# Angle tables of a state-space scan made on GpSimd instead of VectorE, behind each stored block of u

## The chip, the cores and the metric

The kernel runs on one core of one Trainium2 chip. The metric is the device time of one execution in microseconds (us). It is a whole two-layer model in fp32: 4096 tokens, width 1024.

## The reference, cut to what matters

Layer 0 mixes tokens with a diagonal complex state-space model (S5). `u` is the normalised input times `w_in`; each of 64 groups has 64 complex states whose factor per token is `mag * exp(i * li * dt)`:

```python
u = (h @ w_in).astype(f32)
dt = jnp.exp(log_dt.astype(f32))[:, None]
mag = jnp.exp(lr * dt)
ab_re = mag * jnp.cos(li * dt)
ab_im = mag * jnp.sin(li * dt)
...
A_re, A_im, S_re, S_im = lax.associative_scan(
    _complex_affine_combine, (a_re, a_im, bu_re, bu_im), axis=1)
```

Then come a gated linear unit, a mixture of experts, and a second layer with a short convolution and another mixture of experts. The change touches the first stage of layer 0 alone.

## The kernel before

The program is a row of stages, each a block of five engine programs that joins at its end: `ssm_front`, `ssm_scan`, `project`, `moe`, and the same kind again for layer 1. `ssm_front` spans about the first 497 us; `ssm_scan` begins when all engines of the front are through.

**The front stage.** It makes the coefficients of the scan, then for 32 tiles of 128 tokens (i in 0 to 15, s in 0 and 1) it normalises x (VectorE, `norm`, L500 to L504: a sum of squares at L486, a scaling at L494, the added shift at L498), transposes (TensorE, L658), splits the result in a high part (ScalarE, L711) and a low part (VectorE, L508), multiplies by `w_in` in three passes (TensorE, `product`, L139 to L141) and copies the product to a stage buffer (ScalarE, `evacuate`, L719). Four tiles are a block of u. There are two stage buffers.

**GpSimd's program** (L370 to L411). Once the coefficients stand (`t_done`) it makes 32 powers of the complex factor by doubling: six instructions each for widths 1, 2, 4, 8, 16, that is 64 to 1024 columns (L393 to L398). Every instruction is waited for before the next (`Chain`). Then for each of the 8 blocks n of u it waits for the block (`blk_ready`), issues its store (L406), works one chunk of the modulation's partial sums (`later.run`, `PartialSums.run`: eight times a multiplication L215, an addition L217 and the next load L193, then a store L225), waits until the block has landed and signals the buffer free (`stage_free`, L409). ScalarE's `evacuate` of block n + 2 waits for that signal. `CHUNKS` gives one chunk to each block, two to the fourth, none to the last; a second chunk runs behind the signal and waits for the store of the first.

**The angle tables.** The scan turns its states by `exp(i * angle * t)`. The table is the product of a coarse one (16 entries a group) and a fine one (8 entries). Their making is `unit` (renormalise), `squared` and `doubled` on tiles of 64 groups (L513 to L533), in all 95 instructions, dealt over the first six tiles in `rotations` (L560). Then 16 tables of four groups, each in two halves (cosine and sine), are `rot_half` (L548 to L558): three instructions on 128x512 elements, dealt over the 26 later tiles by `halves` (L325). All of this runs on VectorE behind `norm` of the tile. SyncE stores each half to DRAM (`rot_store`, L355 to L358) between its loads of x. `radius` (L535) makes the modulus that goes with the angles and needs the powers; it runs at the third tile.

VectorE's loop over tiles is written out (`each`, L618); TensorE's and ScalarE's are counted loops (`pairs`).

Of the kernel before, what the change touches and what calls it, by code (L numbers as in the profile page):

```python
# [27 lines left out]
ALU = mybir.AluOpType  # L28
# [3 lines left out]
P = 128  # L32
# [39 lines left out]
def pairs(eng, n, body):  # L72

    body(0, True, False)
    with eng.Fori(1, n - 1) as i:
        body(i, False, False)
    body(n - 1, False, True)


def each(n, body):  # L80
    for i in range(n):
        body(i, i == 0, i == n - 1)
# [93 lines left out]
class PartialSums:  # L176
# [14 lines left out]
    def load(self, pool, n):  # L191
        s = n % self.SLOTS
        pool.dma_start(self.buf[s][:], self.w[n // KD][n % KD]).then_inc(self.ld[s], 16)  # L193
# [51 lines left out]
def ssm_front(core, ident, x, norm_g, w_in, lam_re, lam_im, log_dt, b_re, b_im, c_re, c_im, d_skip, tab, u_dram, rot_dram, cond,  # L245
# [9 lines left out]
    BLK, QUARTERS, LANES = 4, 4, 32  # L255
# [7 lines left out]
    t_step, rows_ready, lam_tp, lam_out = (core.sem(f"t_{n}") for n in ("dve_step", "rows_ready", "lam_turned", "lam_out"))  # L263
    c_tp, to_act, to_dve, t_done = (core.sem(f"t_{n}") for n in ("c_turned", "for_act", "from_act", "coefficients"))
    sw, skip_ld, p_step = core.sem("t_clear_step"), core.sem("t_skip_loaded"), core.sem("t_power_step")
    powers, rot_step, rot_ready, rot_st = core.sem("t_powers"), core.sem("t_rot_step"), core.sem("t_rot_ready"), core.sem("t_rot_stored", 2)
    c_ld, b_ld, cond_ready = core.sem("mod_c_loaded"), core.sem("mod_b_loaded"), core.sem("mod_cond")
    m_ld, m_row, m_row_out, m_mm = core.sem("mod_w_loaded", KD), core.sem("mod_row"), core.sem("mod_row_out"), core.sem("mod_spread")
    gain_ld, shift_out = core.sem("a_gain_loaded"), core.sem("a_shift_out")
# [8 lines left out]
    with ExitStack() as ctx:  # L278
# [41 lines left out]
            n, k = q // 4, 2 * (q % 4)  # L320
            return w[:, k:k + 2, n * HALF:(n + 1) * HALF]

        ROT_FIRST = 6

        def halves(i, s):  # L325

            slots, k = NT - ROT_FIRST, 2 * i + s - ROT_FIRST
            if k < 0:
                return []
            return [(j // 2, j % 2) for j in range(2 * NB * k // slots, 2 * NB * (k + 1) // slots)]  # L330

        block = ctx.enter_context(nc.Block())

        @block.sync
        def _(sp):
            for h in range(2):
                hs = slice(h * S, h * S + S)
                sp.dma_start(X[hs], (b_re, b_im)[h][0].rearrange("g p c -> p g c")).then_inc(x_half, 16)
            for h in range(2):
                sp.dma_start(lam[0:S, h, :], lam_re[0]).then_inc(t_ld, 16)  # L340
                sp.dma_start(lam[S:P, h, :], lam_im[0]).then_inc(t_ld, 16)
                sp.dma_start(crow[:, 0, :, h, :], (c_re, c_im)[h][0].rearrange("(a g) c p -> (g c) a p", g=8)).then_inc(rows_ld, 16)
            sp.dma_start(dt_b[:], log_dt.broadcast_to([P, G])).then_inc(t_ld, 16)
            for k in range(KD):
                sp.dma_start(ada[k][:].rearrange("p q n -> p (q n)"), ada_view[k][:, 0:2 * D]).then_inc(m_ld[k], 16)
                if k == 5:
                    for s in range(2):
                        sp.dma_start(xb[s][:], x_view[s]).then_inc(x_ld[s], 16)
            for q in range(KD):
                sp.dma_start(piece(w_raw, q), piece(w_in[0].rearrange("(k p) n -> p k n", p=P), q)).then_inc(w_ld[q], 16)  # L350
            def load(i, s):
                sp.wait_ge(hn_ready[s], i)
                sp.dma_start(xb[s][:], x_view[2 * i + s]).then_inc(x_ld[s], 16)

            def rot_store(i, s):  # L355
                for n, h in halves(i, s):
                    sp.wait_ge(rot_ready, 2 * n + h + 1)
                    sp.dma_start(rot_dram[n][:, h, :], rot[:, h, :]).then_inc(rot_st[h], 16)  # L358

            load(1, 0)  # L360
            load(1, 1)
            for i in range(NT // 2):
                for s in range(2):
                    if i + 2 < NT // 2:
                        load(i + 2, s)
                    rot_store(i, s)
            for h in range(2):
                sp.wait_ge(rot_st[h], 16 * NB)

        @block.gpsimd  # L370
        def _(pool):
# [10 lines left out]
            pool.wait_ge(t_done, 1)  # L382
            pool.wait_ge(m_mm, QUARTERS)
            c = Chain(pool, p_step)
            tt = pool.tensor_tensor
            m = 1
            while m < L:
                sr, si = tab.pr[:, :, 1:m + 1], tab.pi[:, :, 1:m + 1]
# [15 lines left out]
            for n in range(NT // BLK):  # L404
                pool.wait_ge(blk_ready, BLK * n + BLK)
                pool.dma_start(u_view[n ^ 1], stage[:, n % 2, :, :]).then_inc(blk_stored[n % 2], 16)  # L406
                later.run(pool, CHUNKS[n], CHUNKS[n] + (CHUNKS[n + 1] > CHUNKS[n]))
                pool.wait_ge(blk_stored[n % 2], 16 * (n // 2) + 16)
                pool.sem_inc(stage_free, 1)  # L409
                later.run(pool, CHUNKS[n] + 1, CHUNKS[n + 1])  # L410
            later.finish(pool)  # L411

        @block.vector
        def _(dve):
# [95 lines left out]

            r = Chain(dve, rot_step)

            def unit():  # L513
                r(tt(square[:], spin[:], spin[:], ALU.mult))
                r(tt(norm_of[:], square[:, 0, :], square[:, 1, :], ALU.add))
                r(ts(norm_of[:], norm_of[:], -0.5, 1.5, ALU.mult, ALU.add))
                r(tt(spin[:], spin[:], norm_of[:].unsqueeze(1).broadcast_to([P, 2, G]), ALU.mult))

            def squared():
                r(tt(square[:], spin[:], spin[:], ALU.mult))  # L520
                r(stt(out=spin[:, 1, :], in0=spin[:, 0, :], scalar=2.0, in1=spin[:, 1, :], op0=ALU.mult, op1=ALU.mult))
                r(tt(spin[:, 0, :], square[:, 0, :], square[:, 1, :], ALU.subtract))

            def doubled(powers_of, m):
                (sr, si), (dr, di) = ([powers_of[:, h, :, f:f + m] for h in range(2)] for f in (0, m))
                zr, zi = (spin[:, h, :].unsqueeze(2).broadcast_to([P, G, m]) for h in range(2))
                a, b = (rot[:, h, 0:G * m].rearrange("p (g m) -> p g m", m=m) for h in range(2))
                r(tt(dr, sr, zr, ALU.mult))
                r(tt(a, si, zi, ALU.mult))
                r(tt(di, sr, zi, ALU.mult))  # L530
                r(tt(b, si, zr, ALU.mult))
                r(tt(dr, dr, a, ALU.subtract))
                r(tt(di, di, b, ALU.add))  # L533

            def radius():  # L535
                for _ in range(5):
                    r(tt(tab.rad[:], tab.rad[:], tab.rad[:], ALU.mult))
# [6 lines left out]
                r(tt(square[:, 0, :], square[:, 0, :], norm_of[:], ALU.mult))  # L544
                r(tt(square[:, 0, :], square[:, 0, :], tab.rad[:], ALU.add))
                r(ts(tab.rad[:], square[:, 0, :], 0.5, None, ALU.mult))

            def rot_half(n, h):  # L548
                gs = slice(n * BG, n * BG + BG)
                a = [coarse[:, k, gs, :].unsqueeze(3).broadcast_to([P, BG, COARSE, FINE]) for k in range(2)]  # L550
                b = [fine[:, k, gs, :].unsqueeze(2).broadcast_to([P, BG, COARSE, FINE]) for k in range(2)]
                out, term = (o.rearrange("p (g a b) -> p g a b", g=BG, b=FINE) for o in (rot[:, h, :], rot_term[:]))
                if n:
                    dve.wait_ge(rot_st[h], 16 * n)
                r(tt(out, a[0], b[h], ALU.mult))
                r(tt(term, a[1], b[1 - h], ALU.mult))
                r(tt(out, out, term, ALU.add if h else ALU.subtract))
                dve.sem_inc(rot_ready, 1)  # L558

            def rotations(i, s):  # L560
                k = 2 * i + s
                if k == 0:
                    for table in (fine, coarse):
                        r(dve.memset(table[:, 0, :, 0:1], 1.0))
                        r(dve.memset(table[:, 1, :, 0:1], 0.0))
                    unit()
                    for _ in range(3):
                        squared()
                if k == 1:
                    squared()  # L570
                    squared()
                    unit()
                    doubled(fine, 1)
                if k == 2:
                    radius()
                if k == 3:
                    for m in (2, 4):
                        squared()
                        doubled(fine, m)
                if k == 4:  # L580
                    squared()
                    unit()
                    for m in (1, 2):
                        doubled(coarse, m)
                        squared()
                if k == 5:
                    doubled(coarse, 4)
                    squared()
                    unit()
                    doubled(coarse, 8)  # L590
                for n, h in halves(i, s):
                    rot_half(n, h)

            c = Chain(dve, step)
            sum_of_squares(c, 0, 0)
# [15 lines left out]
            def body(i, first, last):  # L611
                for s in range(2):
                    if not (last and s == 1):
                        low(*at(i, s, 1))
                    if not last:
                        norm(*at(i, s, 2))
                    rotations(i, s)
            each(NT // 2, body)  # L618

        @block.tensor  # L620
        def _(pe):
# [2026 lines left out]
```

## Time and profile before

| | us |
|---|---|
| median of three runs | 6446.02 (6437.92 to 6448.84) |
| the profiled execution | 6445.59 |
| its span, first to last instruction | 6443.9 |
| TensorE busy | 6022.0 (93%) |
| VectorE busy | 3449.8 (54%) |
| ScalarE busy | 1965.4 (30%) |
| GpSimd busy | 1731.3 (27%) |

Times are counted from the first instruction of the profiled execution. A row of the timeline shows start, duration, engine, line, operation, output and inputs, and in brackets how long the engine had been idle ahead of it and what ended that. "q" behind an engine's name means its sequencer, that is a signal or a wait rather than arithmetic.

### The profile page before, as it was taken

The numbers are of one execution on the slowest core, as the hardware profiler recorded it, in microseconds if no ns is written. First come the engines' busy times: TensorE is split into PE (matmuls) and PEld (weight loads), VectorE is DVE, ScalarE is ACT, GpSimd is POOL, SyncE is SP. The second block draws the span as 40 slices with busy tenths as digits, with TensorE's granted clock in tenths as the row PEclk, the third lists the DMA queues.
The fourth block names the chain that finished last, engine by engine and source line by source line (L and its number), as shares of the span: only waits on it lengthen the run. The fifth ranks groups of instructions, "written<-read, shape, count | busy, mean of one in ns | idle before, by whom it ended". The sixth has DMA issues, their size and how long they took to land. (4 is left out here: it accounts for less than half of the span.)

```text
span 6443.9 us, 84531 instructions
## 1 busy us (share of the span) xinstructions
PE 6022.0 (93%) x28942; PEld 4915.6 (76%) x28943; DVE 3449.8 (54%) x5035; ACT 1965.4 (30%) x3100; POOL 1731.3 (27%) x1491
## 2 busy tenths in 40 slices
PE   6996979999979999999979999999996999999993
PEld 4875658888758888888868888887885888888882
DVE  7876855554465545555534322223776454556554
ACT  1212432222243434434335200000113342444434
POOL 4684527860012222223210000000000222222222
PEclk8997989999989999999989999999998999999996
DMA  4444554432256766767645534443444665777766
GB/s 152 151 153 132 175 176 164 146 138 80 74 170 201 218 176 202 216 195 215 184 129 201 188 146 166 166 156 120 154 157 148 178 195 163 215 215 241 218 190 250
DMA packets 523522, 1114.28 MB, mean 173 GB/s; under 512 B 39741, under 2 KB 117661, under 8 KB 522345
## 3 DMA queue, kind: packets, MB, share of 16 engines
q1 hardware_dynamic: 411392, 821.84, 36.9%
q0 software_dynamic: 77520, 272.55, 16.5%
q10 hardware_dynamic: 34458, 17.88, 0.9%
q8 instruction: 94, 1.54, 0.1%
q14 instruction: 58, 0.48, 0.0%
HBM read 841.47 MB, written 270.16 MB: 173 GB/s over the span
## 5 line engine op out<-in xcount | busy, mean ns | idle before, releaser
L2100 DVE SCALAR_TENSOR_TENSOR m_o<-m_pO,m_weight_of,m_gate 128x512 f32<-128x512 f32 x320 | 238.2, 748 | 723.0 <-PE m_pO L1848 430.4
L2067 DVE TENSOR_TENSOR m_w_lo<-m_w_raw,m_w_hi 128x1024 fp32r<-128x1024 f32 x512 | 596.8, 1218 | 0.1
L139 PE MATMUL m_pA<-m_w_lo,m_xT_hi 128*128 128x512 f32 x1280 | 516.6, 404 | 6.5 <-DVE m_xT_lo L2078 6.5
L1756 POOL COPY m_gather_now<-m_gather_of 128x1 int32 (+1 forms) x164 | 183.3, 1118 | 1261.5 <-DMA x<-m_o,m_scatter_now 916.9
L1844 PE MATMUL m_pO<-m_w_lo,m_hT_hi 128*128 128x512 f32 x1280 | 512.8, 401 | 0.5 <-ACT m_hT_hi L1908 0.5
L1891 ACT ACTIVATE m_w_hi<-m_w_raw 128x1024 fp32r<-128x1024 f32 x512 | 505.3, 1053 | 0.0
L141 PE MATMUL m_pA<-m_w_hi,m_xT_hi 128*128 128x512 f32 x1280 | 502.4, 393 | 0.0
L140 PE MATMUL m_pA<-m_w_hi,m_xT_lo 128*128 128x512 f32 x1280 | 499.8, 390 | 0.0
L1844 PE MATMUL m_pO<-m_w_hi,m_hT_hi 128*128 128x512 f32 x1280 | 498.9, 390 | 0.0
L139 PE MATMUL m_pB<-m_w_lo,m_xT_hi 128*128 128x512 f32 x1280 | 498.1, 389 | 0.0
L141 PE MATMUL m_pB<-m_w_hi,m_xT_hi 128*128 128x512 f32 x1280 | 498.0, 389 | 0.0
L140 PE MATMUL m_pB<-m_w_hi,m_xT_lo 128*128 128x512 f32 x1280 | 497.9, 389 | 0.0
L1903 ACT ACTIVATE m_xT_hi<-m_pX 128x512 fp32r<-128x512 f32 x320 | 191.5, 599 | 1002.9 <-PE m_pB L141 994.2
L139 PE MATMUL glu_pM<-glu_w_lo,glu_sT_hi 128*128 128x512 f32 x1024 | 409.0, 399 | 1.7 <-DVE glu_w_lo L1434 1.7
L140 PE MATMUL glu_pM<-glu_w_hi,glu_sT_lo 128*128 128x512 f32 x1024 | 400.8, 391 | 0.0
L141 PE MATMUL glu_pM<-glu_w_hi,glu_sT_hi 128*128 128x512 f32 x1024 | 400.0, 391 | 0.0
L2073 DVE TENSOR_TENSOR m_w_lo<-m_w_raw,m_w_hi 128x1024 fp32r<-128x1024 f32 x256 | 306.5, 1219 | 75.9 <-issue 66.0
L1848 PE MATMUL m_pO<-m_w_hi,m_hT_lo 128*128 128x512 f32 x1280 | 342.1, 389 | 0.0
L2078 DVE TENSOR_TENSOR m_xT_lo<-m_pX,m_xT_hi 128x512 fp32r<-128x512 f32 x320 | 220.2, 689 | 203.7 <-ACT m_xT_hi L1903 203.7
L1759 POOL DMA_INDIRECT m_rows<-hn,m_gather_now x164 | 276.8, 1688 | 141.6 <-POOL m_gather_now L1756 133.6
L1897 ACT ACTIVATE m_w_hi<-m_w_raw 128x1024 fp32r<-128x1024 f32 x256 | 256.5, 1051 | 190.4 <-PE m_pO L1848 188.3
L2468 POOL DMA_DIRECT2D zT<-conv_z x62 | 33.6, 541 | 1033.5 <-DVE conv_z L2511 1029.5
(494 smaller groups left out, 13581.2 us busy)
## 6 DMA issues: line engine op xcount, KB each, us to landing
m_w_raw<-in_moe_w_dram SPq DMA_DIRECT2D x384, 1024.0 KB, 8.3
conv_x_hi<-hT_hi SPq DMA_DIRECT2D x24, 2048.0 KB, 8.6
conv_x_lo<-hT_lo SPq DMA_DIRECT2D x24, 2048.0 KB, 13.2
glu_ada<-in_ada_w_dram POOLq DMA_DIRECT2D x96, 256.0 KB
a_x<-in_x_dram SPq DMA_DIRECT2D x32, 512.0 KB, 3.6
a_ada<-in_ada_w_dram POOLq DMA_DIRECT2D x64, 256.0 KB, 3.3
u<-a_stage POOLq DMA_DIRECT2D x8, 2048.0 KB, 13.4
s_u<-u SPq DMA_DIRECT2D x64, 256.0 KB, 6.1
```

The lines of the kernel that those rows point to most:

```text
L139: pe.matmul(out, lh, rl, start=start, stop=False)
L140: pe.matmul(out, ll, rh, start=False, stop=False)
L141: return pe.matmul(out, lh, rh, start=False, stop=stop)
L1759: pool.indirect_dma_start(xg[:], None, hn_dram, bass.IndirectOffsetOnAxis(ap=gx[:, 0:1], axis=0)) \
L1844: pe.matmul(pO[:, n, :], hT_hi[:, k, :], w[:, n, k, :], start=k == 0 and w is w2_low, stop=False)
L1848: last = pe.matmul(pO[:, n, :], hT_lo[:, k, :], w2_high[:, n, k, :], start=False, stop=k == KF - 1)
L1891: act.activation(W13[s][2][:, m, k:k + 2, :], W13[s][0][:, m, k:k + 2, :], ACT.Copy).then_inc(w13_hi, 1)
L1897: act.activation(w2_high[:, n, k:k + 2, :], w2_raw[:, n, k:k + 2, :], ACT.Copy).then_inc(w2_hi, 1)
L2067: tt(W13[s][1][:, m, k:k + 2, :], W13[s][0][:, m, k:k + 2, :], W13[s][2][:, m, k:k + 2, :].bitcast(F32), ALU.subtract).then_inc(w13_lo, 1)
L2073: tt(w2_low[:, n, k:k + 2, :], w2_raw[:, n, k:k + 2, :], w2_high[:, n, k:k + 2, :].bitcast(F32), ALU.subtract).then_inc(w2_lo, 1)
L2078: tt(xT_lo[:, 4 * q:4 * q + 4, :], pX[:, 4 * q:4 * q + 4, :], xT_hi[:, 4 * q:4 * q + 4, :].bitcast(F32), ALU.subtract).then_inc(xt_lo, 1)
L2100: dve.scalar_tensor_tensor(out=ob[:, n, :], in0=pO[:, n, :], scalar=wslot[:, bass.ds(tile_, 1)], in1=gate2[:, n, :], op0=ALU.mult, op1=ALU ...
```

## The change

All of the angle tables is made on GpSimd. The chain of `unit`, `squared` and `doubled` stands ahead of GpSimd's powers, in one piece; `squared` takes four instructions there in place of three. Behind each block of u, after its chunks of the sums, GpSimd makes four halves and issues their stores itself; ahead of the end it waits for the last of them. VectorE keeps `radius`, behind its last tile, and its tile loop becomes a counted one. SyncE keeps the loads of x alone.

```diff
         @block.sync
-            load(1, 0)
-            load(1, 1)
-            for i in range(NT // 2):
-                for s in range(2):
-                    if i + 2 < NT // 2:
-                        load(i + 2, s)
-                    rot_store(i, s)
-            for h in range(2):
-                sp.wait_ge(rot_st[h], 16 * NB)
+            for i in range(1, NT // 2):
+                load(i, 0)
+                load(i, 1)
 ...
         @block.gpsimd
             c = Chain(pool, p_step)
-            tt = pool.tensor_tensor
+            tt, ts = pool.tensor_tensor, pool.tensor_scalar
+            def unit():
+                c(tt(square[:], spin[:], spin[:], ALU.mult))
+                c(tt(norm_of[:], square[:, 0, :], square[:, 1, :], ALU.add))
+                c(ts(norm_of[:], norm_of[:], -0.5, 1.5, ALU.mult, ALU.add))
+                c(tt(spin[:], spin[:], norm_of[:].unsqueeze(1).broadcast_to([P, 2, G]), ALU.mult))
+            def squared():
+                c(tt(square[:], spin[:], spin[:], ALU.mult))
+                c(tt(norm_of[:], spin[:, 0, :], spin[:, 1, :], ALU.mult))
+                c(tt(spin[:, 0, :], square[:, 0, :], square[:, 1, :], ALU.subtract))
+                c(tt(spin[:, 1, :], norm_of[:], norm_of[:], ALU.add))
+            def doubled(table, m):
+                ...
+                c(tt(dr, sr, zr, ALU.mult))
+                c(tt(a, si, zi, ALU.mult))
+                c(tt(di, sr, zi, ALU.mult))
+                c(tt(b, si, zr, ALU.mult))
+                c(tt(dr, dr, a, ALU.subtract))
+                c(tt(di, di, b, ALU.add))
+            for table in (fine, coarse):
+                c(pool.memset(table[:, 0, :, 0:1], 1.0))
+                c(pool.memset(table[:, 1, :, 0:1], 0.0))
+            unit()
+            for _ in range(5):
+                squared()
+            unit()
+            for m in (1, 2, 4):
+                doubled(fine, m)
+                squared()
+            unit()
+            for m in (1, 2, 4):
+                doubled(coarse, m)
+                squared()
+            unit()
+            doubled(coarse, 8)
+            def rot_half(n, h):
+                ...
+                if n:
+                    pool.wait_ge(rot_st[h], 16 * n)
+                c(tt(out, a[0], b[h], ALU.mult))
+                c(tt(term, a[1], b[1 - h], ALU.mult))
+                c(tt(out, out, term, ALU.add if h else ALU.subtract))
+                pool.dma_start(rot_dram[n][:, h, :], rot[:, h, :]).then_inc(rot_st[h], 16)
 ...
                 pool.wait_ge(blk_stored[n % 2], 16 * (n // 2) + 16)
                 pool.sem_inc(stage_free, 1)
                 later.run(pool, CHUNKS[n] + 1, CHUNKS[n + 1])
+                for b in range(n * NB * BLK // NT, (n + 1) * NB * BLK // NT):
+                    rot_half(b, 0)
+                    rot_half(b, 1)
             later.finish(pool)
+            for h in range(2):
+                pool.wait_ge(rot_st[h], 16 * NB)
 ...
         @block.vector
-            def rotations(i, s):
-                ...
                     if not last:
                         norm(*at(i, s, 2))
-                    rotations(i, s)
-            each(NT // 2, body)
+            pairs(dve, NT // 2, body)
+            radius()
```

## Rows read from the trace of the kernel before

**Rows 1.** The page's totals: busy us, share of the span, instructions.

```profile
PE 6022.0 (93%) x28942; PEld 4915.6 (76%) x28943; DVE 3449.8 (54%) x5035; ACT 1965.4 (30%) x3100; POOL 1731.3 (27%) x1491
```

**Rows 2.** Busy time by stretch; then PE's clock, DMA share, GB/s.

```profile
285.00:332.00 47.00, 47.00 (x225) 39.26 (x225) 39.82 (x43) 9.87 (x21) 40.17 (x32) 1.00 0.52 163
...
380.00:432.00 52.00, 44.65 (x197) 36.90 (x196) 37.41 (x39) 8.04 (x17) 46.59 (x37) 0.90 0.48 151
```

**Rows 3.** Waits, 60 to 470: us in total, times, longest.

```profile
POOL u L406 <- ACTq L723: 73.3, 4, 31.2
...
PE a_pT L658 <- DVE a_hn L498: 31.7, 5, 8.9
...
ACT a_stage L719 <- POOLq L409: 14.1, 1, 14.1
```

**Rows 4.** GpSimd's timeline, the powers, 50 to 95.

```profile
50.67 0.64 POOL L393 TENSOR_TENSOR pow<-pow 128x64 f32<-128x64 f32 x1 [44.48 <-PE a_pU L651]
51.40 0.30 POOL L394 TENSOR_TENSOR t_q<-pow 128x64 f32<-128x64 f32 x1
51.78 1.27 POOL L395 TENSOR_TENSOR pow<-pow 128x64 f32<-128x64 f32 x1
...
55.82 0.41 POOL L398 TENSOR_TENSOR pow<-pow,t_q 128x64 f32<-128x64 f32 x1
...
57.28 0.53 POOL L395 TENSOR_TENSOR pow<-pow 128x128 f32<-128x128 f32 x1
...
61.61 1.52 POOL L393 TENSOR_TENSOR pow<-pow 128x256 f32<-128x256 f32 x1
...
71.58 1.10 POOL L393 TENSOR_TENSOR pow<-pow 128x512 f32<-128x512 f32 x1
...
79.04 1.25 POOL L397 TENSOR_TENSOR pow<-pow,t_q 128x512 f32<-128x512 f32 x1
...
92.33 2.21 POOL L398 TENSOR_TENSOR pow<-pow,t_q 128x1024 f32<-128x1024 f32 x1
```

**Rows 5.** GpSimd's timeline, stores of u and chunks of the sums.

```profile
128.95 2.79 POOL L406 DMA_DIRECT2D u<-a_stage  x1 [31.16 <-ACTq L723]
...
190.47 2.79 POOL L406 DMA_DIRECT2D u<-a_stage  x1 [24.31 <-ACTq L723]
193.29 1.89 POOL L215 TENSOR_SCALAR a_ada<-a_ada,cond 128x512 f32<-128x512 f32 x1
...
222.78 0.59 POOL L193 DMA_DIRECT2D a_ada<-in_ada_w_dram  x1 [0.30 <-POOL a_ada_sum L217]
...
228.09 0.55 POOL L225 DMA_DIRECT2D mod_partial<-a_ada_sum  x1
...
325.90 2.60 POOL L215 TENSOR_SCALAR a_ada<-a_ada,cond 128x512 f32<-128x512 f32 x1 [3.05 <-DMA mod_partial<-a_ada_sum]
```

**Rows 6.** GpSimd's timeline, the last store and the scan's first work.

```profile
482.48 2.77 POOL L406 DMA_DIRECT2D u<-a_stage  x1 [9.77 <-ACTq L723]
496.55 5.44 POOL L860 TENSOR_TENSOR s_t2p<-bc,pow 128x512 f32<-128x512 f32 x4 [11.30 <-DVEq L892]
...
508.51 4.09 POOL L860 TENSOR_TENSOR s_t2p<-bc,pow 128x512 f32<-128x512 f32 x4
```

**Rows 7.** Lines L406 and L409 in the front stage.

```profile
  ACTq L723: 83.1, 5
...
L409 POOLq EVENT_SEMAPHORE  x8: 17/17/17, 165.4 to 494.3; - x8
```

**Rows 8.** Groups of instructions, 0 to 1200, shapes kept apart: busy, mean ns.

```profile
L860 POOL TENSOR_TENSOR s_t2p<-bc,pow 128x512 f32 x48 | 81.1, 1708 | 128.6 <-DVE s_pt L908 128.6
L217 POOL TENSOR_TENSOR a_ada_sum<-a_ada,a_ada_sum 128x512 f32<-128x512 f32 x56 | 81.1, 1448 | 4.7
...
L555 DVE TENSOR_TENSOR t_rot<-t_coarse,t_fine 128x512 f32<-128x512 f32 x32 | 37.6, 1175 | 1.0
...
L556 DVE TENSOR_TENSOR t_rot_term<-t_coarse,t_fine 128x512 f32<-128x512 f32 x32 | 32.2, 1005 | 1.1
...
L557 DVE TENSOR_TENSOR t_rot<-t_rot,t_rot_term 128x512 f32<-128x512 f32 x32 | 31.0, 967 | 1.1
```

**Rows 9.** DMA issues, 40 to 500: count, size, median us to landing.

```profile
mod_partial<-a_ada_sum POOLq DMA_DIRECT2D x8, 256.0 KB, 3.4
```

More of the change, by code:

```diff
@@ L265, in ssm_front @@
     sw, skip_ld, p_step = core.sem("t_clear_step"), core.sem("t_skip_loaded"), core.sem("t_power_step")
-    powers, rot_step, rot_ready, rot_st = core.sem("t_powers"), core.sem("t_rot_step"), core.sem("t_rot_ready"), core.sem("t_rot_stored", 2)
+    powers = core.sem("t_powers")
+    rot_step, rot_st = core.sem("t_rot_step"), core.sem("t_rot_stored", 2)
     c_ld, b_ld, cond_ready = core.sem("mod_c_loaded"), core.sem("mod_b_loaded"), core.sem("mod_cond")
@@ L321, in piece @@
             return w[:, k:k + 2, n * HALF:(n + 1) * HALF]
[L323 to L330, printed above, removed]
         block = ctx.enter_context(nc.Block())
@@ L353, in load @@
                 sp.dma_start(xb[s][:], x_view[2 * i + s]).then_inc(x_ld[s], 16)
[L355 to L358, printed above, removed]
-            load(1, 0)
-            load(1, 1)
-            for i in range(NT // 2):
-                for s in range(2):
-                    if i + 2 < NT // 2:
-                        load(i + 2, s)
-                    rot_store(i, s)
-            for h in range(2):
-                sp.wait_ge(rot_st[h], 16 * NB)
+            for i in range(1, NT // 2):
+                load(i, 0)
+                load(i, 1)
         @block.gpsimd
@@ new lines, in doubled @@
+            def doubled(table, m):
+                (sr, si), (dr, di) = ([table[:, h, :, f:f + m] for h in range(2)] for f in (0, m))
+                zr, zi = (spin[:, h, :].unsqueeze(2).broadcast_to([P, G, m]) for h in range(2))
+                a, b = (rot[:, h, 0:G * m].rearrange("p (g m) -> p g m", m=m) for h in range(2))
+                c(tt(dr, sr, zr, ALU.mult))
[4 more added lines that the diff above has]
+                c(tt(di, di, b, ALU.add))
@@ new lines, in rot_half @@
+            def rot_half(n, h):
+                gs = slice(n * BG, n * BG + BG)
+                a = [coarse[:, k, gs, :].unsqueeze(3).broadcast_to([P, BG, COARSE, FINE]) for k in range(2)]
+                b = [fine[:, k, gs, :].unsqueeze(2).broadcast_to([P, BG, COARSE, FINE]) for k in range(2)]
+                out, term = (o.rearrange("p (g a b) -> p g a b", g=BG, b=FINE) for o in (rot[:, h, :], rot_term[:]))
+                if n:
[4 more added lines that the diff above has]
+                pool.dma_start(rot_dram[n][:, h, :], rot[:, h, :]).then_inc(rot_st[h], 16)
@@ L511, in _ @@
             r = Chain(dve, rot_step)
[L513 to L533, printed above, removed]
             def radius():
@@ L546, in radius @@
                 r(ts(tab.rad[:], square[:, 0, :], 0.5, None, ALU.mult))
[L548 to L558, printed above, removed]
-            def rotations(i, s):
[L561 to L592, printed above, removed]
             c = Chain(dve, step)
```

## The prediction

> **What bounds the kernel now.** I read the totals first, then the front stage in stretches, then who waits there, and last GpSimd's own timeline. The totals say that TensorE is busy for 93% of the span, GpSimd for 27% [rows 1]. That average is of no use here: the change lives in the front stage, the first 497 us, so the question is who ends that stage. The stretches of one block of u (four token tiles) show TensorE full at clock 1.00, 47.0 of 47.0 us, with VectorE at 39.8 and GpSimd at 40.2 [rows 2]. So TensorE sets the pace and a block takes 47 us. But GpSimd is close behind, and in the block that carries two chunks of the modulation sums (380 to 432) it is busy 46.6 of 52 us while TensorE is down to 44.7: there GpSimd already set the pace. The waits say the same. GpSimd waited 73.3 us in four stretches for finished blocks, ScalarE once 14.1 us for GpSimd's signal that a stage buffer is free (L409), and TensorE 31.7 us in all for VectorE's normalised rows [rows 3]. Over the whole stage, the last store included, GpSimd's idle time ahead of the stores of u is 83.1 us in five stretches [rows 7]; three of them are shown in place [rows 5, 6]. That is all the room GpSimd has.
>
> The end of the stage is a chain of its own: last block ready, its store issued at 482.5, landed at 494.3 (the last L409 [rows 7]), the scan's first GpSimd work at 496.55 [rows 6]. Whatever GpSimd does behind that store is exposed one for one.
>
> **What leaves VectorE.** 96 instructions of the half tables at 1.175, 1.005 and 0.967 us, or 3.15 us a half [rows 8], and some 95 small ones. VectorE has slack in each block, so this frees no path, except where its small work delayed normalised rows; all of that together is at most the 31.7 us above [rows 3]. The radius (13 small instructions) goes behind VectorE's last tile; even at 1.5 us each, the price of a colliding small one [rows 4], it is 20 us beside a GpSimd tail longer than that. The stores of the halves leave SyncE's queue, where they stood between loads of x; x is not what is waited for. VectorE's unrolled tile loop becomes a counted loop: not in the trace, between nothing and 1 us a tile, and hidden by VectorE's slack. I take nought.
>
> **What enters GpSimd ahead of the powers.** 106 instructions, each waited for by the next, so each costs its time plus a gap of about 0.08 us. Clean prices [rows 4]: 64 columns 0.30 to 0.41, I take 0.38; 128 columns 0.41 to 0.53, I take 0.45 to 0.47; 512 columns 1.10 with a broadcast operand, 1.25 without. 256 columns was never clean; halfway between its neighbours is an estimate of 0.78. So a squaring (four) is 1.9, eleven are 20.9; a renormalising (four) is 2.0, four are 8.0; a doubling of six is 2.8 at width 1, 3.3 at 2, 5.2 at 4, twice over 22.6, and 7.4 at width 8; four memsets 0.8. Sum 59.7 us. Collisions with VectorE come on top: a 64-column one went from 0.3 to over 1 us and a 256-column one took 1.52 while VectorE ran its wide subtractions of w [rows 4]. The powers took 43.9 us (50.67 to 94.5) where the clean prices give 31.2 (2.8 + 3.3 + 5.2 + 7.4, and six of 1024 columns at about 2.08), so 12.7 us went to collisions, which now fall on the new chain; I add 5 for five more tiles of VectorE, and 2 for the first loads of the sums, which are now wanted at once. The first store of u is issued at 50.7 + 59.7 + 31.2 + 12.7 + 5 + 3.2 (clear and first loads) + 2 = 165, where it was 129 [rows 5].
>
> **What enters GpSimd behind each block.** Four halves, each three instructions on 128x512 and a DMA issue. Nearest rows: the broadcasts of the scan, 4.09 us for four, 1.02 each, beside a quiet VectorE [rows 6], and 1.71 on the mean beside a busy one; the plain additions of the sums, 1.45 on the mean [rows 8]. Taking away a third of VectorE's work here leaves fewer collisions, so I take 1.35. Three are 4.05, gaps 0.24, and a DMA behind a computed tile 0.9 (0.3 of waiting and 0.6 of issuing, as one chunk step shows [rows 5]): 5.2 us a half. Ends: 4.5 (clean 1.02, 1.10 and 1.25) and 6.3 (1.71 throughout). The wait for the half's previous store is met: two halves later is 10 us, such a store lands in 3.4 [rows 9]. Were it not, the next store of u and its free signal would stand behind it on GpSimd, and ScalarE and TensorE behind those. A chunk took 35.4 us (193.3 to 228.6) [rows 5]; I take 33.9 with fewer collisions, ends 32.3 and 35.3.
>
> In place, VectorE's half took 3.15 us [rows 8], against the 4.05 of arithmetic that I take for GpSimd; if GpSimd took twice VectorE's time in place, it would be 6.3, which is a rival below. The Trainium skill, GPSIMD Engine Reference, section 3.1, has an addition of two tensors 1.96 times slower on GpSimd than on VectorE; by that figure the arithmetic of a half would be an estimated 6.2 us and the time some 68 us above the sum.
>
> **The sum.** Per block GpSimd now needs 2.9 (store issue) + 33.9 + 20.8 = 57.6 us against TensorE's 47. So from the first store on GpSimd never waits for a block; TensorE waits, because a block can only leave PSUM after GpSimd's signal of two blocks earlier. That signal stands behind the halves of the block before. End of the front stage: 165 + 7 x 2.9 + 8 x 33.9 + 3.1 (the block with two chunks waits for the sums' store [rows 5]) + 28 x 5.2 = 605; the last block: 11.8 for its store to land [rows 6, 7], 20.8 for four halves, 3.2 for the last of them to land, 2.3 to the scan: 643.3. Before it was 496.6, so +146.7 us. The check from the other side: 64.7 + 166.4 of added work, 5 for the first loads and the last landing, less 83.1 of idle time filled and 6 of shorter chunks, is +147. The profiled execution took 6445.59 us (span 6443.9), the median is 6446.02: 6446 + 147 = **6593 us**. The stages behind are untouched.
>
> **The rivals.**
> - *Collisions as in the scan:* a half at 6.3, a chunk at 35.3. 32 x 1.1 + 8 x 1.4 = 46 more: 6639. For it speaks that GpSimd's instructions lie beside VectorE's wide ones in both; against, that VectorE is left with four wide ones a tile.
> - *GpSimd nearly clean:* half 4.5, chunk 32.3, start 10 us earlier: 22 + 13 + 10 = 45 less: 6548.
> - *Twice VectorE's time in place:* arithmetic of 6.3 for 4.05 is 32 x 2.25 = 72 more: 6665. For it, VectorE's 3.15 is from this very place; against it, that figure already holds VectorE's own waiting for GpSimd, and GpSimd's own rows are lower.
> - *TensorE at its lower clock becomes the bound:* its stalls in each block could keep the granted clock down. The one block with a stall had 0.90 in 52 us and 44.7 us busy [rows 2]. It would need under 47/57.6 = 0.82 over whole blocks to outlast GpSimd. At 0.7 a block is 67 us; five blocks give +47: 6640.
> - *Faster:* GpSimd absorbs the work in its 83.1 us, TensorE loses its 31.7 us of waits for VectorE, and the time is 6446 - 32 = 6414. It decides if 64.7 plus 32 halves fit into 83.1, that is a half under 0.6 us. The DMA issue alone is 0.6. If they just fit and TensorE gains nothing, nothing changes: 6446, at the same point.
>
> **How the numbers follow.** The forecast as summed 0.70; nearly clean 0.13; collisions as in the scan 0.10; the factor two 0.02; the clock 0.02; faster 0.01; no change 0.02. The range is 6550 to 6642: it takes in the forecast, and the two neighbours up to their ends, which leaves about 0.15 outside. About 0.2% (13 us) is what a measurement of this kernel can tell from no change: faster by more 0.01, within 0.02, slower by more 0.97.
>
> **What the profile of the changed kernel would show.** The first store of u issued near 165; no idle time of GpSimd ahead of any later store of u; stores 57 to 58 us apart, and near 95 where two chunks lie between; the twelve half-table instructions per block at 1.35 us and a chunk near 34; ScalarE's evacuation waiting for GpSimd's signal from the fourth block on, 130 us or so in sum; TensorE's last product of the front near 575 and the scan's first work near 643; from there the same time as before. Wrong would make it: GpSimd waiting for blocks still (then halves are cheap and the sum too high), TensorE's clock under 0.82 across blocks, or a scan stage that is not as long as before.

## The result and the profile after

The changed kernel takes 6590.82 us (median of four runs, 6585.29 to 6596.17), the kernel before 6447.43 beside it: the ratio is 1.0226, with a 95% interval of 1.0208 to 1.0243. It is slower by 143 us; 6593 was forecast, in a range of 6550 to 6642. The experiments were measured later, each with the kernel before beside it (6442.53 to 6445.34 there); a difference from the changed kernel spans two such occasions, and is given both ways where that matters.

The page's totals of the changed kernel, to be held against rows 1. GpSimd has 200 us more of busy time, VectorE 136 us less, TensorE the same within 10 us:

```profile
span 6594.0 us, 84659 instructions
PE 6031.8 (91%) x28942; PEld 4921.9 (75%) x28943; DVE 3313.9 (50%) x4844; ACT 1965.4 (30%) x3100; POOL 1931.7 (29%) x1725
```

GpSimd's timeline of the changed kernel: the stores of u (L439), which answer to rows 5 and 6, with the first instruction of the last four halves, the last store of a half and the scan's first work:

```profile
170.41 2.80 POOL L439 DMA_DIRECT2D u<-a_stage  x1
...
226.88 2.79 POOL L439 DMA_DIRECT2D u<-a_stage  x1 [0.30 <-issue]
...
285.63 2.78 POOL L439 DMA_DIRECT2D u<-a_stage  x1 [0.35 <-issue]
...
342.65 2.79 POOL L439 DMA_DIRECT2D u<-a_stage  x1 [0.34 <-issue]
...
436.47 2.79 POOL L439 DMA_DIRECT2D u<-a_stage  x1 [0.35 <-issue]
...
493.20 2.78 POOL L439 DMA_DIRECT2D u<-a_stage  x1 [0.58 <-issue]
...
600.37 2.77 POOL L439 DMA_DIRECT2D u<-a_stage  x1 [0.37 <-issue]
612.41 1.06 POOL L414 TENSOR_TENSOR t_rot<-t_coarse,t_fine 128x512 f32<-128x512 f32 x1 [9.27 <-DMA u<-a_stage]
...
629.71 0.58 POOL L417 DMA_DIRECT2D rot<-t_rot  x1 [0.30 <-POOL t_rot L416]
634.89 2.51 POOL L830 TENSOR_TENSOR s_t2p<-bc,pow 128x512 f32<-128x512 f32 x2 [4.60 <-DVEq L862]
```

None of the stores of u behind the first is preceded by a wait for a block any more: the brackets hold 0.3 to 0.6 us of issue where rows 5 had 31.16 and 24.31. The stores are 56.5 to 58.8 us apart, 93.8 across the block with two chunks, and 50.3 between the last two (550.07 to 600.37), where the last chunk has three loads fewer to issue and VectorE is nearly idle (2.75 us busy between 550 and 600). The scan starts at 634.9, where it was 496.6: 138.4 us later, nearly the whole of the difference.

The waits of the changed kernel, 60 to 620 us (engine and line, who was waited for, us in total, times, longest), to be held against rows 3:

```profile
DVE a_hT_lo L546 <- ACT a_hT_hi L681: 276.7, 30, 49.5
ACT a_stage L689 <- POOLq L442: 170.3, 6, 50.8
...
PE a_pT L628 <- DVE a_hn L536: 116.8, 7, 41.4
```

ScalarE now waits six times for GpSimd's signal, and TensorE's waits for normalised rows are that wait handed down: ScalarE can't empty PSUM, the memory that TensorE's products land in, so it does not reach the next tile's high part, so VectorE, which waits for that part (the first line), does not either. The busy time by stretch (TensorE, its weight loads, VectorE, ScalarE, GpSimd, then TensorE's granted clock) shows one block between two stores and one in which TensorE mostly stands:

```profile
227.00:285.00 58.00, 47.95 (x217) 39.77 (x216) 25.14 (x28) 9.73 (x20) 52.71 (x43) 0.91 0.40 127
...
436.00:493.00 57.00, 15.56 (x67) 12.76 (x67) 13.14 (x14) 5.35 (x11) 51.00 (x44) 0.64 0.35 112
```

GpSimd is at 51 to 53 in each; the rest of its 57 or 58 us are the gaps between waited-for instructions. The groups of GpSimd's instructions in the front (busy us, mean ns, idle ahead):

```profile
L215 POOL TENSOR_SCALAR a_ada<-a_ada,cond 128x512 f32<-128x512 f32 x64 | 106.5, 1664 | 5.7 <-DMA mod_partial<-a_ada_sum 3.0
...
L217 POOL TENSOR_TENSOR a_ada_sum<-a_ada,a_ada_sum 128x512 f32<-128x512 f32 x56 | 73.3, 1310 | 4.7
...
L416 POOL TENSOR_TENSOR t_rot<-t_rot,t_rot_term 128x512 f32<-128x512 f32 x32 | 49.6, 1549 | 2.5
L415 POOL TENSOR_TENSOR t_rot_term<-t_coarse,t_fine 128x512 f32<-128x512 f32 x32 | 42.9, 1339 | 2.5
L414 POOL TENSOR_TENSOR t_rot<-t_coarse,t_fine 128x512 f32<-128x512 f32 x32 | 34.9, 1090 | 9.9 <-DMA u<-a_stage 9.3
L417 POOL DMA_DIRECT2D rot<-t_rot x32 | 18.7, 583 | 9.5 <-POOL t_rot L416 9.5
```

The arithmetic of a half is 1.090 + 1.339 + 1.549 = 3.98 us, where VectorE took 3.15 [rows 8].

### The profile page after: what moved, and what is told of

It reads as the page before. It is cut to its first block and busy times, and to the rows that moved or that the text cites. A ratio compares the mean times of both kernels' runs of the same rounds, so it can differ in the third digit from the quotient of the medians.

```text
span 6594.0 us, 84659 instructions
## 1 busy us (share of the span) xinstructions
PE 6031.8 (91%) x28942; PEld 4921.9 (75%) x28943; DVE 3313.9 (50%) x4844; ACT 1965.4 (30%) x3100; POOL 1931.7 (29%) x1725
## 5 line engine op out<-in xcount | busy, mean ns | idle before, releaser
L141 PE MATMUL m_pA<-m_w_hi,m_xT_hi 128*128 128x512 f32 x1280 | 502.6, 393 | 0.0
L141 PE MATMUL m_pB<-m_w_hi,m_xT_hi 128*128 128x512 f32 x1280 | 498.0, 389 | 0.0
L141 PE MATMUL glu_pM<-glu_w_hi,glu_sT_hi 128*128 128x512 f32 x1024 | 400.3, 391 | 0.0
```

What stands on the lines that cost most here:

```text
L141: return pe.matmul(out, lh, rh, start=False, stop=stop)
```

## The experiments

The theory: from its first store of u on GpSimd's program alone sets the length of the front stage, so each microsecond given to it is a microsecond of the kernel, less the idle time that it still had. The rivals: the loss is TensorE's, by its stalls behind the late signal and its restarts at the lower granted clock; or the chain of small instructions is hidden and the halves alone cost.

**The halves alone on GpSimd.** The chain stays on VectorE; GpSimd waits once for its tables.

```diff
         @block.gpsimd
-            unit()
-            for _ in range(5):
-                squared()
...
+                if n == 0:
+                    pool.wait_ge(tables_made, 1)
                 for b in range(n * NB * BLK // NT, (n + 1) * NB * BLK // NT):
                     rot_half(b, 0)
                     rot_half(b, 1)
```

> Only the half tables are moved to GpSimd; the chain of unit, squared and doubled stays on VectorE as before. The result is the reference's. Theory (GpSimd's own program is the bound of the front stage from its first store of u on): the first store of u goes out near 129 instead of 170, everything behind it is as long as in the changed kernel, so about 38 to 41 us less than it: 6552. Rival (the chain is hidden in GpSimd's idle time, only the halves cost): no less than the changed kernel minus 10: 6580 or more.

Measured 6550.63 us, ratio 1.0169 (1.0152 to 1.0186); 40 less than the changed kernel, 38 if each is taken from the kernel before beside it. Its eight stores of u (first and last start behind the durations) and the scan's first work:

```profile
L402 POOL DMA_DIRECT2D u<-a_stage x8: 2771/2788/2792, 128.3 to 566.3; - x8
...
600.80 2.51 POOL L850 TENSOR_TENSOR s_t2p<-bc,pow 128x512 f32<-128x512 f32 x2 [4.58 <-DVEq L882]
```

The first store of u goes out 42.1 us earlier than in the changed kernel, and the scan starts 34.1 earlier. So the chain, too, was on the path; that rival falls. The 8 us between the two are GpSimd's again: it waits 3.7 us for VectorE's tables and 0.7 for a block, and the arithmetic of its chunks takes 3.3 us more in all.

**The last block's halves ahead of the wait for its store.**

```diff
+                if n == NT // BLK - 1:
+                    for b in range(n * NB * BLK // NT, (n + 1) * NB * BLK // NT):
+                        rot_half(b, 0)
+                        rot_half(b, 1)
                 pool.wait_ge(blk_stored[n % 2], 16 * (n // 2) + 16)
                 pool.sem_inc(stage_free, 1)
...
-                for b in range(n * NB * BLK // NT, (n + 1) * NB * BLK // NT):
-                    rot_half(b, 0)
-                    rot_half(b, 1)
+                if n < NT // BLK - 1:
+                    for b in range(n * NB * BLK // NT, (n + 1) * NB * BLK // NT):
+                        rot_half(b, 0)
+                        rot_half(b, 1)
```

> The changed kernel, but the four halves of the last block stand between the issue of the last store of u and the wait for it, not behind the wait. Theory: GpSimd's last chain is exposed one for one, the 9.3 us in which it waited there are filled: 6581, the scan starts 9 us earlier. Rival (TensorE sets the end of the front stage): no difference, 6591.

Measured 6578.97 us, 12 less than the changed kernel, or 9 by the kernels before beside them. The ratio to before is 1.0212 (1.0195 to 1.0229), an interval that overlaps that of the changed kernel, so the times alone don't tell the two apart. The trace does:

```profile
603.49 2.77 POOL L439 DMA_DIRECT2D u<-a_stage  x1 [0.38 <-issue]
...
629.61 2.51 POOL L835 TENSOR_TENSOR s_t2p<-bc,pow 128x512 f32<-128x512 f32 x2 [4.60 <-DVEq L867]
```

The scan starts 26.1 us behind the last store, where the changed kernel has 34.5. The tail is GpSimd's, and 8.4 of the 9.3 us of waiting in it are won. The scan itself starts only 5.3 us earlier, since in this execution the first store of u came 4.3 us later (174.7 for 170.4) with the same code ahead of it.

**The halves' arithmetic twice.**

```diff
-                c(tt(out, a[0], b[h], ALU.mult))
-                c(tt(term, a[1], b[1 - h], ALU.mult))
-                c(tt(out, out, term, ALU.add if h else ALU.subtract))
+                for _ in range(2):
+                    c(tt(out, a[0], b[h], ALU.mult))
+                    c(tt(term, a[1], b[1 - h], ALU.mult))
+                    c(tt(out, out, term, ALU.add if h else ALU.subtract))
```

> The changed kernel with the three instructions of each half done twice (96 more, the same values, no more stores). The result is the reference's. Theory: all of it is on the path, 32 x 4.2 us = 134 more than the changed kernel: 6725. Rival (a good part of the loss is TensorE's restarting at its lower clock or collisions with VectorE, which fall as GpSimd gets slower): under 100 more, below 6690.

**The halves' stores without their arithmetic.**

```diff
+            c(pool.memset(rot[:], 0.5))
             def rot_half(n, h):
...
-                c(tt(out, a[0], b[h], ALU.mult))
-                c(tt(term, a[1], b[1 - h], ALU.mult))
-                c(tt(out, out, term, ALU.add if h else ALU.subtract))
                 pool.dma_start(rot_dram[n][:, h, :], rot[:, h, :]).then_inc(rot_st[h], 16)
```

> The changed kernel without the arithmetic of the halves: a constant is stored 32 times in their place, so the result is not the reference's; the chain ahead of the powers and the 32 store issues stay. Theory: a block costs GpSimd 2.9 + 33 + 2.4 = 38 us, under TensorE's 47, so GpSimd is hidden again but for its late start; the time is back within 15 us of the kernel before: 6440 to 6462. Rival (the late start of 41 us is carried to the end): 6485 or more.

These two are read together. Twice the arithmetic takes 6712.09 us (ratio 1.0420, 1.0402 to 1.0437), none of it 6469.67, once 6590.82: 121.3 us up and 121.1 us down. That the two steps are so alike is in part chance. From the first store of u to the scan the profiles have 346.5 us without the arithmetic, 464.5 with it once and 590.9 with it twice: 126.4 up and 118.0 down.

Upward, GpSimd's rows give the step. The arithmetic of a half goes from 3.98 to 7.88 us, with the gaps of three more instructions 4.13 more, 132 in all; the chunks get 6 us cheaper, as VectorE's share of the time falls (their multiplication is at 1.60 us there, 1.66 with the arithmetic once, 1.79 before). That makes 126, and 126.4 were measured. The expectation of 134 had left out the chunks.

Downward, something came in for what went out. The kernel without arithmetic missed its expectation: it is 25 us above the kernel before (ratio 1.0037, 1.0025 to 1.0050), not within 15. GpSimd's waits in it, 60 to 520 us:

```profile
POOL rot L416 <- DMA rot<-t_rot: 23.4, 10, 5.1
...
POOL u L438 <- ACTq L692: 0.4, 1, 0.4
```

It waits 0.4 us for blocks, where it had 83.1 before [rows 7], but 23.4 us for its own stores. Without the arithmetic the stores of the halves follow each other at once, and each may only be issued when the one two before it has landed, which takes 2.2 to 6.9 us; ten times GpSimd has to wait for that; in the changed kernel that wait never occurs, as the prediction had said. What goes out is 32 times 3.98 us of arithmetic, 0.24 of gaps and the 0.3 in front of each store, 145 us; less 23.4 that is 121, against the 118.0 measured. So the 38 us that I had reckoned for a block lacked the landings. Without them the scan would start at about 497 (520.8 less 23.4, an estimate from these rows), level with the kernel before.

In all three kernels GpSimd waits for no block beyond those 0.4 us, and its own rows account for both steps to within about 3 us. That, and not the straight line, shows that it is never hidden.

**The chain alone on GpSimd.** The half tables stay on VectorE, the radius behind its last tile.

```diff
         @block.gpsimd
+            unit()
+            for _ in range(5):
+                squared()
...
+            pool.sem_inc(tables_made, 1)
...
         @block.vector
             def rotations(i, s):
-                k = 2 * i + s
-                if k == 0:
...
+                if 2 * i + s == ROT_FIRST:
+                    dve.wait_ge(tables_made, 1)
                 for n, h in halves(i, s):
                     rot_half(n, h)
```

> Only the chain (unit, squared, doubled) is moved to GpSimd, ahead of the powers; the half tables stay on VectorE with SyncE's stores, the radius stands behind VectorE's last tile. The result is the reference's. Theory: GpSimd's idle time of 83 us takes the 65 to 73 us of the chain, and VectorE no longer delays the rows of the third and fourth tile (about 15 us of TensorE's waiting): 6430 to 6450, I say 6440. Rival (each microsecond moved to GpSimd is lost): 6446 + 65 = 6510.

Measured 6455.02 us against 6442.53, ratio 1.0018 (1.0009 to 1.0027). Between the two and near the theory, but outside its 6430 to 6450 and 15 above its number. Its waits, 60 to 520 us:

```profile
ACT a_stage L712 <- POOLq L451: 61.7, 2, 45.5
...
PE a_pT L651 <- DVE a_hn L540: 48.0, 4, 36.7
POOL u L448 <- ACTq L716: 10.5, 2, 6.8
```

GpSimd took the chain in its idle time, all but 10.5 us of it. But block 2 could not leave PSUM for 45.5 us, because the signal for block 0 stands behind a chunk, behind a store that is issued at 175 and not at 129.

**The signal ahead of most of the chunk.** The two rivals differ most on the signal's place. `steps` is `run` counted in steps, eight to a chunk:

```diff
-                later.run(pool, CHUNKS[n], CHUNKS[n] + (CHUNKS[n + 1] > CHUNKS[n]))
+                mid = min(CHUNKS[n] * KD + 3, CHUNKS[n + 1] * KD)
+                later.steps(pool, CHUNKS[n] * KD, mid)
                 pool.wait_ge(blk_stored[n % 2], 16 * (n // 2) + 16)
                 pool.sem_inc(stage_free, 1)
-                later.run(pool, CHUNKS[n] + 1, CHUNKS[n + 1])
+                later.steps(pool, mid, CHUNKS[n + 1] * KD)
```

In the changed kernel:

> The changed kernel with GpSimd's signal that a stage buffer is free given after three of the eight steps of the chunk, some 15 us behind the store's issue, and not behind the whole chunk. The same work in all. The result is the reference's. Theory (GpSimd's own program is the bound, it never waits for a block): TensorE's and ScalarE's waits in the front stage shrink by some 15 to 20 us a block and the time stays, 6591 within 8. Rival (the loss is TensorE's stalls behind the signal and its restarts at the lower clock): 6560 or less.

Measured 6581.14 us, ratio to before 1.0213 (1.0199 to 1.0227). That is 10 less than the changed kernel, just outside the theory's 8, and 21 above the rival; taken each from the kernel before beside it, it is 7.6 less, and the intervals of the two ratios overlap, so no gain is shown. The last products of the front (line L141, first and last start behind the durations), in the changed kernel and in this one:

```profile
L141 PE MATMUL a_pU<-a_w_hi,a_hT_hi x512: 387/389/628, 57.4 to 563.9; 128*128 128x512 f32 x171
```

```profile
L141 PE MATMUL a_pU<-a_w_hi,a_hT_hi x512: 387/389/628, 58.8 to 542.3; 128*128 128x512 f32 x171
```

TensorE is through 21.6 us earlier, and the scan starts at 633.0 instead of 634.9. So TensorE's earlier end bought nothing. ScalarE's waits shrank less than expected, since a block that starts earlier also meets the next signal earlier:

```profile
ACT a_stage L693 <- POOLq L446: 144.1, 6, 52.6
```

Of the 8 to 10 us in the medians 2 are seen in the front stage; whether the others are more than the scatter of few runs stays open (below).

In the kernel with the chain alone on GpSimd:

> The chain alone on GpSimd (the half tables on VectorE), with the same early signal. The result is the reference's. Without the early signal this took 6455, GpSimd had 10.5 us of idle time left ahead of its stores of u, and ScalarE waited 45.5 and 16.2 us for the signal. Theory (GpSimd is full and the signal's lateness costs no more than the idle time left): 6446. Rival (the two waits for the signal are the whole loss against VectorE's gain): 6432.

Measured 6446.43 us beside 6445.34, ratio 1.0002 (0.9993 to 1.0011): no difference to before, and 9 to 11 us back from the kernel with the late signal, as the 10.5 us of idle time allowed. Even with VectorE relieved and the signal early, a full GpSimd ends where the kernel before ended.

In the kernel before:

> The kernel before with the early signal. The result is the reference's. Theory: the one stall in the block with two chunks is gone, 9 us: 6434. Rival: 6443, no difference.

Measured 6436.47 us beside 6445.34, ratio 0.9990 (0.9981 to 0.9999): 9 us less by the medians, and an interval that only just leaves out no difference. The scan starts at 488.2 instead of 496.6.

**Where the room in the kernel before is.** VectorE's chain begins in the third tile's time, beside GpSimd's powers. VectorE's timeline of the kernel before:

```profile
83.83 2.00 DVE L520 TENSOR_TENSOR t_square<-t_turn 128x128 f32<-128x128 f32 x1
85.87 2.02 DVE L521 SCALAR_TENSOR_TENSOR t_turn<-t_turn 128x64 f32<-128x64 f32 x1
87.93 2.10 DVE L522 TENSOR_TENSOR t_turn<-t_square 128x64 f32<-128x64 f32 x1
...
94.66 0.23 DVE L522 TENSOR_TENSOR t_turn<-t_square 128x64 f32<-128x64 f32 x1
```

The same instruction takes 2.10 us beside GpSimd's powers of 1024 columns and 0.23 when the last of them is through. The Trainium skill, SBUF — State Buffer, section "SBUF: two separate sides", has the pair of ports that VectorE and GpSimd share as an exclusive lock: a GpSimd instruction, or one of VectorE with two inputs in SBUF, that starts first holds it to its end, and the other engine is blocked that long. The trace agrees: these rows take 2.0 to 2.3 us, one for each of GpSimd's powers of 1.96 to 2.24 us beside them. The edit begins the chain and the radius two tiles later, and with them the halves:

```diff
-        ROT_FIRST = 6
+        ROT_FIRST = 8
...
-                if k == 0:
+                if k == 2:
...
-                if k == 5:
+                if k == 7:
```

> The kernel before with VectorE's chain and radius begun two tiles later, the halves from the ninth tile, the chunks as before. The result is the reference's. Theory: small instructions of VectorE take 2 us beside GpSimd's wide powers and 0.3 us behind them, so TensorE waits about 15 us less: 6432. Rival (no collision, the chain is simply long): 6447.

Measured 6434.39 us against 6442.53, ratio 0.9982 (0.9973 to 0.9991). Busy time between 78 and 101 us (TensorE first), before and here:

```profile
78.00:101.00 23.00, 14.49 (x56) 11.76 (x56) 21.77 (x24) 2.26 (x5) 18.65 (x14) 0.80 0.19 58
```

```profile
78.00:101.00 23.00, 22.49 (x96) 18.86 (x97) 15.05 (x15) 4.38 (x9) 21.85 (x14) 0.87 0.18 51
```

TensorE is busy 22.49 us instead of 14.49, all eleven of VectorE's line L522 take 0.23 us, and the scan starts 15.2 us earlier. The rival falls. The medians show 8 us of the 15 expected; the other 7 are not explained, and what the later halves add or take was not tried by itself.

**The first chunk in GpSimd's first idle time.**

```diff
-    CHUNKS = (0, 1, 2, 3, 5, 6, 7, 8, 8)
+    CHUNKS = (1, 2, 3, 4, 5, 6, 7, 8, 8)
...
             later.start(pool)
+            later.run(pool, 0, 1)
```

> The kernel before, but with the first chunk of the modulation's sums ahead of the first block, in GpSimd's idle 31 us there, and one chunk in each of the next seven blocks, so that no block has two. The result is the reference's. Theory (the 14 us wait of ScalarE for GpSimd's signal in the two-chunk block stalls TensorE by 8 to 9 us): 6438. Rival (the time is made up elsewhere): 6447, no difference.

Measured 6437.98 us, ratio 0.9994 (0.9985 to 1.0003). The number is the theory's, but the kernel before took 6442.53 beside it and not 6446: that is 5 us less where 8 to 9 were expected, and the interval includes no difference. The wait for the signal is gone from the trace, but the front is only 3.3 us shorter: GpSimd's chunk now lies beside VectorE's chain, VectorE's last step on the fifth tile begins at 115.7 instead of 110.3, and the first store of u waits until 134.4.

With the later chain as well:

> The kernel before with the early chunk, and VectorE's chain and radius begun two tiles later, when GpSimd's powers are done, the halves from the ninth tile. The result is the reference's. Theory: 9 us from the chunk and about 15 us from the rows that VectorE's slowed chain had delayed: 6423. Rival (the chain delays rows wherever it stands): 6438.

Measured 6431.61 us, ratio 0.9985 (0.9976 to 0.9994), between the theory's 6423 and the rival's 6438 and not apart from the later chain alone (6434.39). The gains don't add as expected. That the early chunk takes from the later chain what it gives is argued from the first stores of u (137.8 and 176.5, then 235.2, where GpSimd waited 19.7 us) and was not tried by itself.

The later chain with the early signal instead:

> The kernel before with VectorE's chain two tiles later (6434 by itself) and the early signal. The result is the reference's. Theory: the two gains add, 6425. Rival (the later chain has used what the signal would give): 6434.

Measured 6423.52 us beside 6445.34, ratio 0.9963 (0.9949 to 0.9976). Here they add: 22 us by the medians, 0.37% by the ratio, faster than the kernel before, and the lowest of all. The scan starts at 475.0.

**Where the front ends, and the time.** From each profile the start of the scan, less that of the kernel before (496.5), beside the difference of the medians:

| kernel | scan starts | later than before | medians |
|---|---|---|---|
| changed | 634.9 | 138.4 | 143.4 |
| halves alone | 600.8 | 104.3 | 105.7 |
| last halves ahead | 629.6 | 133.1 | 134.0 |
| arithmetic twice | 763.0 | 266.5 | 267.1 |
| stores only | 520.8 | 24.3 | 24.7 |
| chain alone | 505.5 | 9.0 | 12.5 |
| changed, early signal | 633.0 | 136.5 | 135.8 |
| chain alone, early signal | 495.2 | -1.3 | 1.1 |
| before, early signal | 488.2 | -8.3 | -8.9 |
| first chunk early | 493.2 | -3.3 | -4.6 |
| chain late, first chunk early | 483.8 | -12.7 | -10.9 |
| chain late | 481.3 | -15.2 | -8.1 |
| chain late, early signal | 475.0 | -21.5 | -21.8 |

The front stage accounts for the difference in each of them, to within 5 us but for the later chain, where 7 are left. One profile is one execution: with the same code ahead of it, the first store of u came at 170.4, 174.7 and 171.7 us in the changed kernel, the one with the last halves ahead and the one with the early signal, so a few us of this column are scatter.

## Why the prediction was right

**The bound** was read rightly: GpSimd was close behind TensorE, its 83.1 us of idle time were all its room, and it became the bound from the first store on. That no signal or clock of TensorE takes part is shown by the early signal (TensorE ends 21.6 us earlier, the scan starts 1.9 earlier) and by the three doses of arithmetic, in which GpSimd's own rows give the time and it waits for no block. TensorE's granted clock did fall: its mean was 0.70 between 170 and 227 us, 0.64 between 436 and 493 and 0.68 between 550 and 600, under the 0.82 that I had named as the point of danger. It did no harm, because TensorE was busy for only 20.3, 15.6 and 14.3 us there; the 0.82 had been worked out for a block of full work, and the blocks with some 47 us or more were at 0.88 to 0.94. As a sign of being wrong it was badly chosen.

**The terms**, in the profiled execution:

| term | forecast | measured |
|---|---|---|
| first store of u | 165 | 170.4 |
| a chunk, mean of eight, without the 3 us of waiting | 33.9 | 32.7 |
| four halves | 20.8 | 21.5 four times, 19.8, 19.9, then 17.9 twice |
| last store of u to the scan | 38.1 | 34.5 |
| start of the scan | 643.3 | 634.9 |

The misses partly cancel, and that the sum came out near is to that extent luck: the start is 5 us above, the chunks 10 below, the halves of seven blocks 2 below, the tail 4 below, and the store issues 2 above, together the 8 us by which the scan started early.

- The start was 5 us short. The chain with its memsets took 80.2 us (47.67 to 127.9) for 59.7 of clean cost, and the powers behind it 39.3 for 31.2. The clean prices held (64 columns 0.29 to 0.42, 256 columns 0.64 to 0.76 where I had 0.78, 512 columns 1.07 to 1.09). What I under-counted are collisions: 28.6 us of them in place of 12.7 + 5; that GpSimd could begin 3 us earlier, and that the 2 us for the first loads were not needed, took some of it back. The costliest are those of the widest powers, 2.91 to 3.12 us for 2.08, beside VectorE's sum of squares, scaling and shift of one tile. One reading of rows 4 was off as well: the first dear 64-column instructions (51.8 to 55.7) lie beside VectorE's scaling and shift of tiles, not beside its subtractions of w, which begin at 58.4.
- The chunk was 1.2 us too dear, eight times, the largest miss. I had taken it too near to its price beside a VectorE that also made the halves.
- The tail was 3.6 too long: four halves beside a quiet VectorE are 17.9 us, at 1.08, 1.07 and 1.26 the three, and I had used the price of a busy one.
- The halves were sized well: 3.98 us of arithmetic against 4.05, that is 1.33 an instruction against 1.35. Twice VectorE's time in place, 6.3, was wrong: 3.98 is 1.26 times the 3.15, and the rows that I had put against it decide.

Three of the sums don't close. The terms up to the start of the scan add up to 643.1 and not 643.3. The check from the other side takes off 6 us for shorter chunks, where 8 times 35.4 less 33.9 is 12; with 12 it gives 141, and so was not the confirmation that it seemed. And the range was to take in both neighbours, but begins at 6550, above the 6548 of the lower one.

**The step that failed** is "the stages behind are untouched", as a reading of one execution. A scan stage that is not as long as before was one of the signs of being wrong that I had named, and it showed. The profiled execution is 150.1 us longer than the one of before; 138.4 are the front, 7.9 the scan and 3.8 what follows. In the thirteen other profiles, whose scan is the same code, it takes 441.9 to 450.9 us from its first work to the first transpose of the next stage, in the changed kernel 454.6; what follows takes 5500.2 to 5504.8 in all of them. There is no order in this by the state of the front stage: the halves alone and the doubled arithmetic both have 442.6. So the code behind is untouched, but a single execution of it scatters by more than 7 us. That my total of 6593 came so near to 6590.8 is luck: the front was forecast 8 us too long, and the medians lie 5 us further apart than the front explains (the profiled execution 12). Whether the changed kernel's median holds some lasting part of that is open; the early signal's kernel has no such excess, which would explain what its medians show beyond the front, but no run here tested it.

**Two marks were wrong in detail.** ScalarE's first wait for the signal comes at the third block, not the fourth, 45.6 us long, because the late first store delays the first signal to 204.4; and the waits sum to 170, not 130. TensorE's last product ended near 564, not 575. Neither is on the path.

## What to carry to other kernels

Before work is moved to an engine with a low busy share, add up its idle time in that very stage, and ask what stands behind it in its queue: here 83 us of room met some 240 us of work (80 for the chain, 161 for the halves), and what was beyond the room was lost, less about 20 us by which the chunks and the powers got cheaper once VectorE was relieved: 138 us. A signal that frees a buffer should stand as soon behind its transfer as the transfer lands, not behind a piece of filler work; that cost the kernel before some 9 us, and where the engine with the filler work is full, moving it bought nothing that could be told from scatter. When work is taken out as an experiment, look whether a wait has come in for it: here 23 us did. Small instructions on VectorE or GpSimd are best kept out of the time in which the other one runs wide ones of two inputs.

## What the runs showed of the hardware that was not expected

GpSimd's wide instructions can be lengthened more than once in a row when VectorE's are wide too. GpSimd's timeline of the changed kernel, and VectorE's under it:

```profile
155.78 2.06 POOL L428 TENSOR_TENSOR pow<-pow 128x1024 f32<-128x1024 f32 x1
157.92 2.91 POOL L429 TENSOR_TENSOR t_q<-pow 128x1024 f32<-128x1024 f32 x1
160.91 3.12 POOL L430 TENSOR_TENSOR pow<-pow,t_q 128x1024 f32<-128x1024 f32 x1
164.10 3.10 POOL L431 TENSOR_TENSOR pow<-pow,t_q 128x1024 f32<-128x1024 f32 x1
```

```profile
159.59 2.33 DVE L532 SCALAR_TENSOR_TENSOR a_hn<-a_x,a_stat,a_gain 128x1024 f32<-128x1024 f32 x1
161.95 3.15 DVE L536 TENSOR_TENSOR a_hn<-a_hn,a_shift 128x1024 f32<-128x1024 f32 x1
```

Both engines lose: about 1 us a piece on GpSimd, 1 and 2 us on VectorE, whose same instructions took 1.28 and 1.23 us alone. The rows fit an order in which the two take turns: L430 ends 2.11 us after L532 has ended (161.92 to 164.03), L536 ends 1.07 us after L430, and L431 2.10 us after L536, each about its own length. On GpSimd a two-input instruction of 512 columns takes 1.06 to 1.08 us with broadcast inputs and 1.26 with two plain ones, with VectorE quiet, though the broadcast patterns here have four dimensions with runs of eight.
